# One hybrid attention and linear-attention layer on eight cores: bias lines stored once, and the small constants packed into two transfers

## The chip, the cores and the metric

The kernel runs on the 8 cores of one Trainium2 chip, all with the same program. No core exchanges data with another. Each core owns 256 of the 2048 token rows and writes them to its own output; whatever it needs of earlier rows it computes again from the input. The metric is device time in microseconds (us) of the slowest core. The engines are called as in the profile: PE is TensorE (PEld is its weight load), DVE is VectorE, ACT is ScalarE, POOL is GpSimd and SP is SyncE, which here only issues DMAs. L464 is line 464 of the kernel before.

## What is computed

The reference is one decoder layer with two kinds of heads side by side. All projections come from one matrix, the token mixing is half windowed attention with a learned sink and a relative-position bias (T5 buckets), half gated linear attention (GLA), and a final norm follows. Cut to what matters here:

```python
h = rmsnorm(x, norm_gain)
q_a, k_a, v_a, z_a, q_g, k_g, v_g, z_g, r_g = split(h @ w_in)       # 1024 x 2832

# windowed attention: 8 heads of 64, 2 kv heads, blocks of 128 queries x 256 keys
dist = qi[:, None] + 128 - ci[None, :]
in_window = (dist >= 0) & (dist < 128)
bias = rel_bias[t5_causal_bucket(dist)]                             # 32 buckets x 8 heads
scores = where(in_window & key_exists, q @ k.T / 8 + bias, -1e30)
m = maximum(max(scores), sink)
p = exp(scores - m);  attn = (p / (sum(p) + exp(sink - m))) @ v * silu(z_a)

# GLA: 4 heads, keys of 64, values of 128, a decay for each key column
gk = log_sigmoid(r_g @ w_gate_up + b_gate) / 16                     # cumulated over the sequence
state = exp(gk) * state + k^T v;  o = q @ state                     # done in chunks in the reference
gla = rmsnorm(o, gla_norm_gain) * silu(z_g)

out = rmsnorm(x + concat([attn, gla]) @ w_out, final_norm_gain)
```

The bias depends on query and key only through their distance, so a head has one line of numbers: 128 distances inside the window, and a very negative number on either side. Row p of the 128 x 256 bias tile of a head is that line, read from a place that moves by one element from row to row.

## The kernel before, in words

Every fp32 matrix operand is split into a high and a low fp32r part, and each product is three matmuls. ACT writes the high part (a copy with the norm gain as scale), and DVE subtracts it for the low part.

The program has two stages. The first is a loop over 8 pairs (`q` = 0 to 7) of 128-row token tiles: the core's own 256 rows are pair 0, and the 14 tiles after them are earlier rows, or zeros. For each tile PE computes the GLA keys and the 16 gate columns (L1465), their transposes (L1475), the gate (L1484), sums of log decays over later rows (L1493 to L1503), and for tiles 2 to 15 it accumulates the products of decayed keys and x in four PSUM banks (L1519), which carry the state that reaches the core's own rows. Between these, ACT and DVE split the weights of the second stage piece by piece. The second stage projects the core's own rows with seven weight groups of 1024 x 512 (L1541), makes the scores (L1655), the softmax and both mixings, and multiplies by w_out.

All order is written out by hand, engine by engine, with semaphores. SP issues every DMA in one list, on one hardware queue (q1). A weight piece is 512 KB and goes through one of two buffers, `w_raw[:, n % 2]`; `load_w` (L464) waits on `w_lo` until DVE has read the piece before the last. The input tiles go through three buffers (`xt_raw`, transposed, L442) and four (`x_raw`, L455).

The small constants: `gain_col` (norm_gain, 8 values for each partition) is the first DMA of all (L466), and ACT waits for it ahead of its first split. `up_raw` takes three copies of w_gate_up (16 x 256) and of the row b_gate in six DMAs (L478, L479), after POOL has cleared it; ACT waits for all six before it goes on to input tile 3. `rel_t`, `sink`, `gla_gain_col` and `pen` are four more DMAs (L486 to L491), for which POOL waits.

The bias: POOL writes `line` (8 partitions, one for each head, by 384) with 32 small additions, one for each run of equal buckets (L614), eight in each of the turns `q` = 0 to 3. At the end of turn `q` = 4, SP stores the line of each head 128 times over to DRAM, `bias_lines` of 8 x 128 x 384 (L510). After the first stage eight loads (L518) read it with 3 * 128 - 1 elements between rows, which shifts the line by one from row to row; POOL adds `pen` (whether earlier keys exist) to the first 128 columns (L661), and DVE adds the bias to the scores (L1241). After the scores of the first tile, eight loads of half the size bring the first 128 columns back without `pen`.

Of the kernel before, what the change touches and what calls it, by code (L numbers as in the profile page):

```python
# [20 lines left out]
F32 = mybir.dt.float32  # L21
# [86 lines left out]
def hybrid_block(nc, xt, x, halo, w_kr, w_groups, norm_gain, w_gate_up, b_gate, rel_bias, sinks, gla_norm_gain,  # L108
                 final_norm_gain, out):
    line_dram = nc.dram_tensor("bias_lines", (AH, P, 3 * P), F32)  # L110
    runs = bucket_runs()

    with ExitStack() as ctx:
# [13 lines left out]
        gain_col = sb("gain_col", [P, KT])  # L127
        gla_gain_col = sb("gla_gain_col", [P, 1])
        pen = sb("pen", [P, 1])
# [6 lines left out]
        sink = sb("sink", [P, AH])  # L136
# [32 lines left out]
        with ExitStack() as scope:  # L169
# [28 lines left out]
            rel_t = s1("rel_t", [AH, NUM_BUCKETS])  # L198
# [53 lines left out]
        gain_loaded = sem("gain_loaded")  # L252
        const_loaded = sem("const_loaded")
        up_loaded = sem("up_loaded")
        up_cleared = sem("up_cleared")
# [114 lines left out]
        def w_gain(g, kt):  # L370
# [3 lines left out]
            return gla_gain_col[:, 0:1] if kt >= HALF else 1.0  # L374
# [58 lines left out]
        N_UP = 6  # L433
        WARM_UP = 24

        with nc.Block() as block:
            @block.sync
            def _(sp):
# [18 lines left out]
                def load_w(g, kt):  # L457
                    n = w_piece(g, kt)
                    if g == G_KR:
# [6 lines left out]
                sp.dma_start(gain_col[:], norm_gain.rearrange("l (k p) -> (l p) k", p=P),  # L466
                             allow_slow_non_contiguous=True).then_inc(gain_loaded, 16)
# [1404 lines left out]
```

## Time and profile before

| what | value |
|---|---|
| median of 3 runs | 277.66 us (276.55 to 277.78) |
| the profiled execution: span of its slowest core (core 1) | 275.1 us |
| spans of the 8 cores | 269.4 to 275.1 us |
| PE busy | 227.7 us (83% of the span) |
| DVE, ACT, POOL busy | 170.8, 148.5, 79.3 us |
| moved by DMA | 38.71 MB, mean 141 GB/s |

The span runs from the first to the last instruction of a core. The profile gives no other time for its own execution; what a run's time has around the span is therefore read as the median less the span, 277.66 - 275.1 = 2.6 us. In the rows further down, "idle before <-" tells how long an engine stood still before an instruction and what ended it, and an SPq row is the time in which SP issued a DMA, not the transfer. A row merges neighbouring instructions of one line.

### The profile page before, as it was taken

What the parts mean: (1) busy time and instruction counts of PE and PEld (TensorE: products, weight loads), DVE (VectorE), ACT (ScalarE), POOL (GpSimd) and SP (SyncE); (2) the same over time, 40 slices, a digit from 0 to 9 for tenths busy, and PEclk for the clock granted to TensorE, in tenths of its full rate; (3) what the DMA queues carried; (4) which work ended last, traced back from release to release, by engine and by line L of the source; (5) the groups of instructions that cost most, each with busy time, mean ns of one, the idle gap of its engine ahead of it and who ended that gap; (6) DMA issues with size and microseconds to landing.
All of it is one profiled execution on the core that took longest, in us unless ns stands there. A gap on an engine that the chain in (4) does not pass through costs nothing.

```text
span 275.1 us, 4959 instructions; the slowest of 8 cores (269.4 to 275.1 us)
## 1 busy us (share of the span) xinstructions
PE 227.7 (83%) x1424; PEld 201.1 (73%) x1424; DVE 170.8 (62%) x290; ACT 148.5 (54%) x297; POOL 79.3 (29%) x140
## 2 busy tenths in 40 slices
PE   4695967898989999800399999989999999999990
PEld 4684966797978899800398899867998676788890
DVE  0642557869696989600478785454999766576423
ACT  3644754677483858100556445166694987467221
POOL 3012256949476535200152000030000124231101
PEclk9899799999999999975579999999999999999996
DMA  5989687474747445664500424755364250558011
GB/s 89 286 207 239 217 251 263 107 274 102 210 156 226 152 113 88 118 96 71 204 4 5 150 39 139 177 179 157 89 163 135 76 152 4 150 119 262 6 76 76
DMA packets 15823, 38.71 MB, mean 141 GB/s; under 512 B 3203, under 2 KB 7094, under 8 KB 15670
## 3 DMA queue, kind: packets, MB, share of 16 engines
q1 hardware_dynamic: 15798, 38.41, 51.0%
q8 instruction: 12, 0.20, 0.3%
q14 instruction: 13, 0.11, 0.1%
HBM read 35.78 MB, written 2.62 MB: 140 GB/s over the span
## 4 chain that ended last, share of the span: by engine, by line
PE 52%; DMA 20%; POOL 8%; SPq 6%; issue 5%; DVE 4%; ACT 3%; POOLq 0%; DVEq 0%; ACTq 0%
PE acc L1541 26%; DMA w_raw<-w_groups 11%; PE m_bank L1519 8%; DMA xt_raw<-xt 8%; POOL line L614 3%; PE m_bank L1585 2%; PE m_bank L1568 2%; SPq L455 2%; PE m_bank L1655 1%; PE sfx L1674 1%; PE m_bank L1635 1%; PE m_bank L1634 1%; POOL tot L600 1%; PE sfx L1703 1%; PE acc L1703 1%
## 5 line engine op out<-in xcount | busy, mean ns | idle before, releaser
L1541 PE MATMUL acc<-w_slot,xt_own 128*128 128x512 f32 x240 | 59.1, 397 | 1.2 <-ACT vb L939 1.2
L1541 PEld LDWEIGHTS acc<-w_slot,xt_own 128*128 128x128 f32 x240 | 44.0, 189 | 11.4 <-issue 2.5
L1519 PE MATMUL m_bank<-kw_s,x_s 128*128 128x256 f32 x336 | 46.1, 294 | 3.3 <-DVE kw_s L1113 3.2
L1519 PEld LDWEIGHTS m_bank<-kw_s,x_s 128*128 128x128 f32 x336 | 43.6, 201 | 4.8 <-issue 4.7
L414 ACT ACTIVATE w_slot<-w_raw,gain_col 128x512 fp32r<-128x512 f32 x40 | 26.4, 719 | 37.6 <-DMA w_raw<-w_groups 37.6
L424 DVE SCALAR_TENSOR_TENSOR w_slot<-w_raw,gain_col,w_slot 128x512 fp32r<-128x512 f32 x40 | 28.0, 745 | 30.1 <-ACT w_slot L414 30.0
L1465 PE MATMUL acc<-wkr,xt_s 128*128 128x272 f32 x240 | 33.2, 291 | 3.6 <-DVE xt_s L1022 2.8
L1465 PEld LDWEIGHTS acc<-wkr,xt_s 128*128 128x128 f32 x240 | 31.0, 188 | 4.8 <-issue 4.7
L573 POOL TENSOR_SCALAR ms<-ss 128x1 f32<-128x1 f32 x16 | 3.9, 243 | 74.4 <-ACT junk L711 74.1
L1484 PE MATMUL g_bank<-up_s,r_t 128*128 128x256 f32 x14 | 3.4, 327 | 21.3 <-DVE r_t L1153 21.3
L1022 DVE TENSOR_TENSOR xt_s<-xt_raw,xt_s 128x1024 fp32r<-128x1024 f32 x13 | 16.6, 1281 | 5.9 <-ACT xt_s L698 5.6
L1042 DVE TENSOR_TENSOR x_s<-x_raw,x_s 128x1024 fp32r<-128x1024 f32 x14 | 19.4, 1386 | 0.5
L711 ACT ACTIVATE junk<-x_raw 128x1024 bf16<-128x1024 f32 x16 | 16.8, 1050 | 3.6 <-DMA x_raw<-x 3.6
L1484 PEld LDWEIGHTS g_bank<-up_s,r_t 128*128 128x128 f32 x14 | 2.3, 206 | 22.0 <-issue 22.0
L1541 PE MATMUL acc<-w_slot,mix_t 128*128 128x512 f32 x72 | 17.1, 395 | 0.0
L614 POOL TENSOR_SCALAR line<-zline,rel_t 8x1 f32<-8x1 f32 (+11 forms) x32 | 16.4, 541 | 0.0
L1541 PEld LDWEIGHTS acc<-w_slot,mix_t 128*128 128x128 f32 x72 | 13.5, 188 | 3.1
L698 ACT ACTIVATE xt_s<-xt_raw 128x1024 fp32r<-128x1024 f32 x11 | 11.6, 1051 | 6.1 <-DMA xt_raw<-xt 6.1
L1465 PE MATMUL m_bank<-wkr,xt_s 128*128 128x272 f32 x72 | 11.3, 317 | 1.7 <-DVE xt_s L1022 1.7
L639 POOL TENSOR_TENSOR gate_s<-z_s,rden 128x512 f32<-128x512 f32 x2 | 2.4, 1197 | 35.7 <-ACT z_s L881 35.7
L576 POOL TENSOR_TENSOR rstd<-ms,neg_half 128x1 f32<-128x1 f32 x16 | 11.4, 713 | 2.7 <-POOL ms L573 0.5
L1465 PEld LDWEIGHTS m_bank<-wkr,xt_s 128*128 128x128 f32 x72 | 10.6, 214 | 1.9 <-issue 1.9
(204 smaller groups left out, 404.5 us busy)
## 6 DMA issues: line engine op xcount, KB each, us to landing
w_raw<-w_groups SPq DMA_DIRECT2D x28, 512.0 KB, 4.7
x_raw<-x SPq DMA_DIRECT2D x16, 512.0 KB, 7.1
xt_raw<-xt SPq DMA_DIRECT2D x14, 512.0 KB, 7.8
bias_lines<-line SPq DMA_DIRECT2D x1, 1536.0 KB
xt_raw<-xt SPq DMA_DIRECT2D x4, 256.0 KB, 6.6
bias<-bias_lines SPq DMA_DIRECT2D x8, 128.0 KB, 3.2
y<-x SPq DMA_DIRECT2D x1, 1024.0 KB, 8.6
out<-probs_t SPq DMA_DIRECT2D x2, 320.0 KB, 2.2
```

Source lines behind the costliest of these rows:

```text
L414: nc.scalar.activation(w_home(g)[:, 0, kt, :], w_raw_at(g, kt), ACT.Copy, scale=w_gain(g, kt)).then_inc(w_hi, 1)
L424: nc.vector.scalar_tensor_tensor(out=w_home(g)[:, 1, kt, :], in0=w_raw_at(g, kt), scalar=w_gain(g, kt), in1=w_home(g)[:, 0, kt, :].bitcast ...
L576: nc.gpsimd.tensor_tensor(rstd[:, cols], ms[:, cols], neg_half[:, 0:1], ALU.pow)\
L614: nc.gpsimd.tensor_scalar(line[:, a:b], zline[:, 0:b - a], rel_t[:, k:k + 1], None, ALU.add).then_inc(line_set, 1)
L698: nc.scalar.activation(xt_split(i)[:, 0], xt_raw[:, i % 3], ACT.Copy).then_inc(xt_hi, 1)
L711: nc.scalar.activation(junk[:], x_raw[:, i % 4, :], ACT.Square, accum_out=ss[:, i:i + 1]).then_inc(ss_ready, 1)
L1022: nc.vector.tensor_tensor(xt_split(i)[:, 1], xt_raw[:, i % 3], xt_split(i)[:, 0].bitcast(F32), ALU.subtract).then_inc(xt_lo, 1)
L1042: nc.vector.tensor_tensor(x_s[:, i % 2, 1, :], x_raw[:, i % 4, :], x_s[:, i % 2, 0, :].bitcast(F32), ALU.subtract).then_inc(x_lo, 1)
L1465: last = nc.tensor.matmul(dst, src[:, a, kt, :], wkr[:, w, kt, :], start=(kt == 0 and n == 0), stop=(kt == KT - 1 and n == 2))
L1484: last = nc.tensor.matmul(g_bank[:, n * 2 * P:(n + 1) * 2 * P], a, b, start=True, stop=True)
L1519: last = nc.tensor.matmul(m_bank[kt // 2][:, kt % 2 * GKW:kt % 2 * GKW + GKW], x_s[:, s, a, kt * P:(kt + 1) * P], kw_s[:, w, s, :], start= ...
L1541: last = nc.tensor.matmul(acc[b][:, :], src, w_home(g)[:, w, kt, :], start=(kt == 0 and n == 0), stop=(kt == KT - 1 and n == 2))
```

## The change

Four things are done.

1. `bias_lines` has one line for each head, (8, 384), and the store writes it once. The line is laid down the other way round (`bucket_runs` starts at column 127 with distance 0 and goes up). Row p of the load starts at element p: the step over the partitions is +1 where it was 383, and both have 256 (or 128) elements in a row. The tile in SBUF thus has its columns reversed; POOL adds `pen` to columns 128 to 255, the second set of loads fills these, and DVE reads the bias with step -1.
2. norm_gain, gla_norm_gain, the halo penalty, the sinks and the transposed rel_bias are put by the host in one array of 128 x 50, loaded by one DMA, the first of all. Its columns take the place of the five tiles. ACT waits for it where it waited for `gain_col`, POOL where it waited for the four.
3. The host also lays out `up` (128 x 256, zeros included). One DMA loads it, behind input tile 3 and x tile 1 where the six DMAs stood ahead of them. POOL's clearing of `up_raw` and SP's wait for it go.
4. The 32 additions that write `line` stay 32, eight for each turn, with the short runs first.

```diff
@@ bucket_runs
-    for j in range(P, 2 * P):
-        b = bucket(2 * P - 1 - j)
+    for j in range(P - 1, 2 * P - 1):
+        b = bucket(j - (P - 1))
@@ hybrid_block
-    line_dram = nc.dram_tensor("bias_lines", (AH, P, 3 * P), F32)
+    line_dram = nc.dram_tensor("bias_lines", (AH, 3 * P), F32)
@@ SP
-                sp.dma_start(gain_col[:], norm_gain.rearrange("l (k p) -> (l p) k", p=P),
-                             allow_slow_non_contiguous=True).then_inc(gain_loaded, 16)
+                sp.dma_start(const[:], consts).then_inc(const_loaded, 16)
...
                 load_x(0)
-                sp.wait_ge(up_cleared, 1)
-                for c in range(3):
-                    sp.dma_start(up_raw[32 * c:32 * c + GR, :], w_gate_up[0]).then_inc(up_loaded, 16)
-                    sp.dma_start(up_raw[32 * c + GR:32 * c + GR + 1, :], b_gate).then_inc(up_loaded, 16)
                 load_xt(3)
                 load_x(1)
+                sp.dma_start(up_raw[:], up).then_inc(up_loaded, 16)
                 load_xt(4)
                 load_x(2)
                 load_xt(5)
                 load_x(3)
-                sp.dma_start(rel_t[:], rel_bias.rearrange("b h -> h b"),
-                             allow_slow_non_contiguous=True).then_inc(const_loaded, 16)
-                sp.dma_start(sink[:], sinks[0].partition_broadcast(P)).then_inc(const_loaded, 16)
-                sp.dma_start(gla_gain_col[:], gla_norm_gain.rearrange("l v -> v l"),
-                             allow_slow_non_contiguous=True).then_inc(const_loaded, 16)
-                sp.dma_start(pen[:], halo).then_inc(const_loaded, 16)
...
-                        sp.dma_start(line_dram.ap(), line[:].unsqueeze(1).to_broadcast((AH, P, 3 * P)))\
-                          .then_inc(line_stored, 16)
+                        sp.dma_start(line_dram.ap(), line[:]).then_inc(line_stored, 16)
...
-                    sp.dma_start(bias[:, h, 0:cols],
-                                 bass.AP(line_dram, h * P * 3 * P + P - 1, [[3 * P - 1, P], [1, cols]]))\
+                    sp.dma_start(bias[:, h, first:2 * P],
+                                 bass.AP(line_dram, h * 3 * P + first, [[1, P], [1, 2 * P - first]]))\
@@ POOL
-                nc.gpsimd.memset(up_raw[:], 0.0).then_inc(up_cleared, 1)
...
-                        pool.wait_ge(const_loaded, 64)
+                        pool.wait_ge(const_loaded, 16)
...
-                nc.gpsimd.tensor_scalar(bias[:, :, 0:P], bias[:, :, 0:P], pen[:, 0:1], None, ALU.add)\
+                nc.gpsimd.tensor_scalar(bias[:, :, P:2 * P], bias[:, :, P:2 * P], pen, None, ALU.add)\
@@ ACT
-                act.wait_ge(gain_loaded, 16)
+                act.wait_ge(const_loaded, 16)
...
-                act.wait_ge(up_loaded, 16 * N_UP)
+                act.wait_ge(up_loaded, 16)
@@ DVE
-                                                bias[:, h:h + 2, :], ALU.add).then_inc(sc_drained[b], 1)
+                                                bias[:, h:h + 2, ::-1], ALU.add).then_inc(sc_drained[b], 1)
```

Only SP's list changes its order. At its start, from the first x tile to input tile 5, it was this (xt_raw and x_raw are the two forms of the input, up_raw the gate weights):

```order
L455 DMA x_raw<-x 128x1024
L478 DMA up_raw<-w_gate_up 16x256
L479 DMA up_raw<-b_gate 1x256
L478 DMA up_raw<-w_gate_up 16x256
L479 DMA up_raw<-b_gate 1x256
L478 DMA up_raw<-w_gate_up 16x256
L479 DMA up_raw<-b_gate 1x256
L442 DMA xt_raw<-xt 128x1024
L455 DMA x_raw<-x 128x1024
```

And now, of the same engine at the same place:

```order
L458 DMA x_raw<-x 128x1024
L445 DMA xt_raw<-xt 128x1024
L458 DMA x_raw<-x 128x1024
L480 DMA up_raw<-up 128x256
L445 DMA xt_raw<-xt 128x1024
L458 DMA x_raw<-x 128x1024
```

Six issues have become one, and it stands behind two transfers of 512 KB that it stood ahead of. At the end of turn 4, where the line is stored (bias_lines), SP's list was:

```order
L455 DMA x_raw<-x 128x1024 x2
L510 DMA bias_lines<-line 1024x1x384
L464 DMA w_raw<-w_groups 128x1024
L455 DMA x_raw<-x 128x1024 x2
L464 DMA w_raw<-w_groups 128x1024 x6
```

It is now:

```order
L458 DMA x_raw<-x 128x1024 x2
L503 DMA bias_lines<-line 8x384
L467 DMA w_raw<-w_groups 128x1024
L458 DMA x_raw<-x 128x1024 x2
L467 DMA w_raw<-w_groups 128x1024 x6
```

The store stays at its place and has 8 rows where it had 1024. What stands behind it is the same.

## Rows read from the trace of the kernel before

**Rows 1.** The page: busy tenths of PE, its clock and DMA, in 40 slices.
```profile
PE   4695967898989999800399999989999999999990
...
PEclk9899799999999999975579999999999999999996
DMA  5989687474747445664500424755364250558011
```

**Rows 2.** The waits: engine, line, what for: us in total, times, longest.
```profile
ACT w_slot L414 <- DMA w_raw<-w_groups: 39.5, 9, 20.8
```

**Rows 3.** The chain that ended last, 98 to 142 us: start, us, what.
```profile
100.35 31.55 DMA w_raw<-w_groups
...
141.26 2.80 PE acc L1541 x12
```

**Rows 4.** Instructions in order of time, 96 to 144 us: start, us, engine, line.
```profile
96.96 0.80 SPq L510 DMA_DIRECT2D bias_lines<-line  x1
...
102.27 3.04 PE L1519 MATMUL m_bank<-kw_s,x_s 128*128 128x256 f32 x24
...
107.06 7.67 SPq L455 DMA_DIRECT2D x_raw<-x  x2
...
113.12 1.40 DVE L424 SCALAR_TENSOR_TENSOR w_slot<-w_raw,gain_col,w_slot 128x512 fp32r<-128x512 f32 x2
...
114.76 1.68 PE L1519 MATMUL m_bank<-kw_s,x_s 128*128 128x256 f32 x12
...
135.41 0.77 PE L1484 MATMUL g_bank<-up_s,r_t 128*128 128x256 f32 x2 [18.98 <-DVE r_t L1153]
...
140.79 0.69 DVE L1093 TENSOR_TENSOR ls_s<-ls,ls_s 128x512 fp32r<-128x512 f32 x1
...
143.90 0.63 PE L1493 MATMUL sfx<-ls_s,later 128*128 128x512 f32 x2
```

**Rows 5.** Stretches: us, busy PE, PEld, DVE, ACT, POOL; clock, DMA share, GB/s.
```profile
2.00:3.00 1.00, 0.00 (x0) 0.00 (x0) 0.00 (x0) 0.33 (x1) 0.80 (x3) 1.00 0.26 2
30.00:35.00 5.00, 5.00 (x35) 5.00 (x34) 2.26 (x4) 2.79 (x5) 2.17 (x5) 0.81 0.48 153
122.00:130.00 8.00, 0.00 (x0) 0.00 (x0) 0.00 (x0) 0.00 (x0) 0.00 (x0) 0.50 0.46 55
190.00:216.00 26.00, 26.00 (x165) 22.12 (x165) 24.05 (x47) 18.02 (x42) 1.35 (x1) 1.00 0.52 138
250.00:251.00 1.00, 1.00 (x6) 0.82 (x5) 0.14 (x1) 0.91 (x3) 0.08 (x1) 1.00 0.94 348
```

**Rows 6.** The page: DMA issues, KB each, median us to landing.
```profile
w_raw<-w_groups SPq DMA_DIRECT2D x28, 512.0 KB, 4.7
x_raw<-x SPq DMA_DIRECT2D x16, 512.0 KB, 7.1
```

**Rows 7.** Instructions in order of time, 6 to 37 us.
```profile
9.36 1.51 SPq L478 DMA_DIRECT2D up_raw<-w_gate_up  x1
...
14.91 0.35 SPq L442 DMA_DIRECT2D xt_raw<-xt  x1
...
21.69 1.06 ACT L698 ACTIVATE xt_s<-xt_raw 128x1024 fp32r<-128x1024 f32 x1 [2.15 <-DMA xt_raw<-xt]
...
24.72 1.06 ACT L711 ACTIVATE junk<-x_raw 128x1024 bf16<-128x1024 f32 x1 [1.97 <-DMA x_raw<-x]
```

**Rows 8.** Instructions in order of time, 170 to 194 us.
```profile
170.28 4.55 SPq L518 DMA_DIRECT2D bias<-bias_lines  x8
...
178.20 2.88 POOL L661 TENSOR_SCALAR bias<-bias,pen 128x1024 f32<-128x1024 f32 x1 [31.31 <-DMA bias<-bias_lines]
...
180.22 1.34 ACT L414 ACTIVATE w_slot<-w_raw,gain_col 128x512 fp32r<-128x512 f32 x2 [7.17 <-DMA w_raw<-w_groups]
...
183.15 5.71 PE L1541 MATMUL acc<-w_slot,xt_own 128*128 128x512 f32 x24 [1.25 <-ACT vb L939]
```

**Rows 9.** Line L1241: ns min/median/max, first and last start us.
```profile
L1241 DVE TENSOR_TENSOR probs<-m_bank,bias x8: 680/682/691, 193.7 to 213.6; 128x512 f32<-128x512 f32 x8
```

More of the change, by code:

```diff
@@ L105, with hybrid_block @@
 SCALE_CUT = 5 * D // 8
-def hybrid_block(nc, xt, x, halo, w_kr, w_groups, norm_gain, w_gate_up, b_gate, rel_bias, sinks, gla_norm_gain,
-                 final_norm_gain, out):
-    line_dram = nc.dram_tensor("bias_lines", (AH, P, 3 * P), F32)
+CC_GAIN, CC_GLA, CC_PEN, CC_SINK, CC_REL = 0, KT, KT + 1, KT + 2, KT + 2 + AH
+CC = CC_REL + NUM_BUCKETS
+UP_COPIES = 3
+def hybrid_block(nc, xt, x, consts, up, w_kr, w_groups, final_norm_gain, out):
+    line_dram = nc.dram_tensor("bias_lines", (AH, 3 * P), F32)
     runs = bucket_runs()
@@ L126, in hybrid_block @@
         ident = sb("ident", [P, P])
-        gain_col = sb("gain_col", [P, KT])
-        gla_gain_col = sb("gla_gain_col", [P, 1])
-        pen = sb("pen", [P, 1])
+        const = sb("const", [P, CC])
+        gain_col, gla_gain_col = const[:, CC_GAIN:CC_GAIN + KT], const[:, CC_GLA:CC_GLA + 1]
+        pen, sink = const[:, CC_PEN:CC_PEN + 1], const[:, CC_SINK:CC_SINK + AH]
+        rel_t = const[0:AH, CC_REL:CC_REL + NUM_BUCKETS]
         neg_half = sb("neg_half", [P, GH])
@@ L373, in w_gain @@
                 return gain_col[:, kt:kt + 1]
-            return gla_gain_col[:, 0:1] if kt >= HALF else 1.0
+            return gla_gain_col if kt >= HALF else 1.0
         def w_piece(g, kt):
@@ L515, in _, with load_bias @@
                 prefix_done(sp)
-                def load_bias(h, cols, loaded):
-                    sp.dma_start(bias[:, h, 0:cols],
-                                 bass.AP(line_dram, h * P * 3 * P + P - 1, [[3 * P - 1, P], [1, cols]]))\
+                def load_bias(h, first, loaded):
+                    sp.dma_start(bias[:, h, first:2 * P],
+                                 bass.AP(line_dram, h * 3 * P + first, [[1, P], [1, 2 * P - first]]))\
                       .then_inc(loaded, 16)
                 for h in range(AH):
-                    load_bias(h, 2 * P, bias_loaded)
+                    load_bias(h, 0, bias_loaded)
                 for kt in range(0, KT, 2):
@@ L608, in _ @@
                     if q == 0:
[L609 removed]
+                        pool.wait_ge(const_loaded, 16)
                         pool.wait_ge(line_set, 2)
[L611 removed]
+                        nc.gpsimd.tensor_scalar(nsink[:], sink, -1.0, None, ALU.mult).then_inc(nsink_set, 1)
                     for a, b, k in runs[per_turn * q:per_turn * q + per_turn]:
@@ L1253, in bias_max @@
                         dve.wait_ge(nmx_ready, 2 * t + 2)
-                        nc.vector.tensor_tensor(sinkd[:, t], sink[:], nmx[:, t], ALU.add).then_inc(sinkd_ready, 1)
+                        nc.vector.tensor_tensor(sinkd[:, t], sink, nmx[:, t], ALU.add).then_inc(sinkd_ready, 1)
                 def denominators(t):
@@ L1823, in build_program @@
     out = nc.dram_tensor("out", (2, P, D), F32, kind="ExternalOutput").ap()
-    hybrid_block(nc, given("xt", (PAIRS, P, 2, KT, P)), given("x", (PAIRS, P, 2, D)), given("halo", (P, 1)),
-                 given("w_kr", (P, KT, KR)), given("w_groups", (7, P, KT, NW)), given("norm_gain", (1, D)),
-                 given("w_gate_up", (1, GR, GKW)), given("b_gate", (1, GKW)), given("rel_bias", (NUM_BUCKETS, AH)),
-                 given("sinks", (1, AH)), given("gla_norm_gain", (1, GV)), given("final_norm_gain", (D,)), out)
+    hybrid_block(nc, given("xt", (PAIRS, P, 2, KT, P)), given("x", (PAIRS, P, 2, D)), given("consts", (P, CC)),
+                 given("up", (P, GKW)), given("w_kr", (P, KT, KR)), given("w_groups", (7, P, KT, NW)),
+                 given("final_norm_gain", (D,)), out)
     return nc
@@ L1849, with on_partitions @@
               cols(C_ZA, AW), cols(C_ZG, GW), w_mix[:, :NW], w_mix[:, NW:]]
+    def on_partitions(v, n=1):
+        return np.asarray(v).reshape(n, P).T
+    consts = np.zeros((P, CC), np.float32)
+    consts[:, CC_GAIN:CC_GAIN + KT] = on_partitions(norm_gain, KT)
+    consts[:, CC_GLA:CC_GLA + 1] = on_partitions(gla_norm_gain)
+    consts[:, CC_SINK:CC_SINK + AH] = np.asarray(sinks).reshape(1, AH)
+    consts[:AH, CC_REL:CC_REL + NUM_BUCKETS] = np.asarray(rel_bias).T
+    up = np.zeros((P, GKW), np.float32)
+    for c in range(UP_COPIES):
+        up[32 * c:32 * c + GR] = np.asarray(w_gate_up)[0]
+        up[32 * c + GR] = np.asarray(b_gate)[0]
     shared = {
@@ L1864 @@
         tiles = tiles.reshape(PAIRS, 2, P, D)
+        own = consts.copy()
+        own[:, CC_PEN] = NEG if c == 0 else 0.0
         in_maps.append(shared | {
+            "consts": own,
             "x": np.ascontiguousarray(tiles.transpose(0, 2, 1, 3)),
             "xt": np.ascontiguousarray(tiles.reshape(PAIRS, 2, P, KT, P).transpose(0, 4, 1, 3, 2)),
-            "halo": np.full((P, 1), NEG if c == 0 else 0.0, np.float32),
         })
```

11 lines of the change are left out of this document (1 added, 10 removed).

## The prediction

> **What bounds the kernel now.** I read four views in this order. The page first [rows 1]: PE is busy 83% of the span, its digits are 8 or 9 nearly everywhere, but there are two slices of 0 and one of 3 about the middle (slices 18 to 20 of 6.9 us each, 117 to 138 us), and at the same place the granted clock goes down to 5. So this is a kernel bound by PE with one hole in it, and besides that some digits of 4 to 7 in the first 30 us, where the DMA digits are 8 and 9.
>
> Then the waits: the longest that ACT has is for a weight piece, and 20.8 us of its 39.5 us are one single wait [rows 2]. The chain of waits says which: one transfer of w_raw takes 31.55 us, from 100.35 to 131.9 us [rows 3]. The table of DMAs gives 4.7 us for the middle one of 28 such pieces [rows 6]. In order of time, what SP issued right ahead of it is the store of bias_lines, at 96.96 us [rows 4]. It holds 8 x 128 x 384 x 4 bytes = 1.57 MB, on the same queue. While PE and everything else stand still, the DMA share is 0.46 at 55 GB/s [rows 5]: about 7 or 8 of the 16 engines are busy, and 1.57 MB at 50 GB/s takes 31 us. The store is thus what the weight piece waits for, and nothing else moves then.
>
> The Trainium skill (DMA: Bandwidth & Descriptors, "Why a DMA increments its semaphore by 16 and not by 1") says that a DMA issued from SP runs on the largest number of engines up to 16 that divides the slowest dimension of both sides. Here that is 8, and the share of 0.46 agrees. By that rule the new store still runs on 8 engines, but with one row for each; a cure that kept 1024 rows on 16 engines would still take half of the 31 us.
>
> **Part 1: the store.** It shrinks from 1024 rows to 8 (12 KB), a transfer well below the smallest of the table. The piece issued at 100.35 us then lands after about 4.7 us [rows 6], at 105. ACT is free for it at 131.9 - 20.8 = 111.1 us [rows 2, 3], so it never waits. What is late next is worked out forward from there.
>
> - ACT splits the piece by 111.1 + 1.34 = 112.5 (1.34 for two halves, as in rows 8), squares x tile 14 until 113.7, and copies r_t when PE has transposed, at about 115.4.
> - DVE starts its low parts at 113.12 [rows 4]. It now has four, not two, at 0.70 each: until 115.9, then 0.4 for r_t, 116.3. PE has finished the work ahead at 114.76 + 1.68 = 116.4 [rows 4]. Both are ready together, so the gate matmul (L1484) starts at about 116.5; before it was 135.41.
> - From there to the sums over decays (L1493): the 24 state matmuls at full clock end 3.3 us after L1484 starts (0.25 for the gate, then 3.04) [rows 4], and 12 of L1541 take 2.80 [rows 3]. That is 122.6; before it was 143.90 [rows 4]. The difference is 21.3. About 19 of it is the wait, the rest is the 24 matmuls that ran at half clock after it (granted clock 0.50 [rows 5], the 1.2 GHz level, after an idle PE).
> - A second chain ends there too: the logarithms and splits of the gate on ACT and DVE, 140.79 + 0.69 - 135.41 = 6.1 us after L1484 starts [rows 4]. 116.5 + 6.1 = 122.6, the same, so it takes nothing away.
> - Can x tile 14 be late? It is issued at 107.06 [rows 4] and needed at 112.5, 5.4 us later. The median landing of x tiles is 7.1 us [rows 6], which counts those behind the busy queue of the start. With the queue empty I take that of a weight piece of the same size, 4.7, and it is in time; with 7.1 it costs 1.7 us.
>
> After 144 us PE is on the chain almost without a break, and each load there is released by a buffer, so it moves with the rest; the pieces that were landed during the hole (x tiles 14 and 15) are not needed sooner than they now come. I take -21.2, bounds -18 and -21.5.
>
> **Part 2: the loads of the bias.** Size and count are unchanged. They lie on the path: the first eight are issued from 170.3 on, a weight piece behind them holds ACT for 7.17 us until 180.22, and PE then stands still for 1.25 us until 183.15 [rows 8]. So each us that they gain or lose shows, up to 1.25 us of gain. No row shows loads whose 128 rows overlap nearly wholly. The nearest is gain_row, which gives one row of 4 KB to all 128 partitions: with it in the queue the rate is 348 GB/s [rows 5], so reading one place many times is not slow. I take 0, bounds -1.2 and +8 (a rival below). The second eight hide behind PE's work.
>
> DVE reads the bias with step -1 in 8 instructions of 682 ns for 512 elements [rows 9], a rate of one element at a time. I take no change; bounds 0 and +4 (below).
>
> **Part 3: the constants.** Three places in the first 45 us, where tiles are awaited from a busy queue.
>
> - The first DMA. In the us from 2 to 3 the queue has a share of 0.26 and 2 GB/s [rows 5]: packets of four bytes, 1024 of them. Now 128 rows of 200 bytes. Worth 0 to 0.8 us for the first weights.
> - up. SP needs 14.91 - 9.36 = 5.55 us to issue the six [rows 7] and holds back tile 3 by that, though the queue is mostly full anyway. Against it stands the new place: ACT takes tile 3 only after up, which now lands behind x tile 1. Before, tile 3 was taken at 21.69 and x tile 1 at 24.72, both waited for [rows 7]. If all loads come 2 to 3 us sooner the new order costs nothing; if only 0.5 us sooner, up lands about 24.7 - 0.5 + 0.4 and tile 3 is late by 2.9 us, of which PE's later idle stretches take back a part.
> - The four loads of constants. Behind them the share falls to 0.48 for 5 us (30 to 35) [rows 5], where the slices before had 8 and 7 tenths and more [rows 1]; a full queue would have done the same in 2.4 us. So 0 to 2.6 us for tiles 6 and 7, which PE awaits.
>
> The sum lies between -5 and +2; I take -2.0, since core 1, which sets the span, shows the slack most. The 32 additions on POOL are the same number and stay beside other work.
>
> **Sum.** 275.1 - 21.2 + 0 - 2.0 = 251.9 us of span. With 2.6 us around it, 254.5 us; the median of the runs less the same 23.2 us is the same number.
>
> **The rivals.**
>
> 1. The stall goes, but the head gives nothing, or loses to the new place of up. For: ACT's list is strict, and tile 3 stands behind the wait. Against: PE's idle stretches right after it. 277.7 - 21.2 + 1.5 = 258.0.
> 2. The overlapping reads are slow. The rows of one load all start within 508 bytes; were they served one after another, the eight loads, now landed 178.20 - 170.3 = 7.9 us after the first issue [rows 8], would take twice that and push the weight piece and PE by 8 us: 254.5 + 8 = 262.5. Against: the 348 GB/s with gain_row. The skill has a mechanism of this kind (same page, "Latency and other measured facts"): rows of all partitions that fall on the same memory channel halve the rate, seen there with large power-of-two steps; no run here shows it.
> 3. The same mechanism on the other side: the change is slower than before if it eats all 23.2 us, that is if 1.05 MB take 7.9 + 23.2 = 31 us, 34 GB/s or less. The scores would then wait for the bias as well. Only the old store was ever that slow (50 GB/s), and it went through 8 engines. At 30 GB/s: 35 - 7.9 = +27, so 281.6.
> 4. The reversed operand halves DVE's rate: 8 x 0.68 = 5.5 us more of DVE work between 193 and 214. DVE is busy 24.05 of 26 us there [rows 5], so 1.95 is hidden and about 3.5 reaches PE: 258.0.
> 5. The store isn't what held the piece, and the hole stays for another reason: then only the head is left, about 275.7. Against it is the share of 0.46 with all waits pointing to one transfer.
>
> **How the numbers follow.** The forecast 0.72 (its own range 251 to 258), rival 1 0.13, rival 2 0.05, rival 3 0.02, rival 4 0.06, rival 5 0.02. The low end, 250.5, is a head that gives its full 5 us (251.5) and the bias loads their 1.2. The high end is rivals 1 and 4 with 1 us over them, 259.0. 0.5% (1.4 us) is about what a measurement can tell here. Only rival 3 is slower (0.02); between lies next to nothing (0.01); faster is 0.97.
>
> **What would show it.** Right: one gate-to-gate step of about 15 us across 107 to 123 us with no wait of ACT for w_raw over 2 us there; no slice of PE at 0 and no clock of 5 in the middle; w_raw landing in at most 8 us everywhere; L1241 at 0.68 us; the first bias landing within 8 us of its issue. In the head: the first L1493 of core 1 comes about 2 us sooner than before. Wrong: PE at 0 in any slice but the last; a wait of POOL's bias addition that ends over 10 us after the first bias load is issued; tile 3 taken by ACT later than 23 us, with the first L1493 no sooner than before.

## The result, and the profile after

| | before | after |
|---|---|---|
| median of the runs | 277.26 us (276.55 to 277.78) | 260.88 us (258.26 to 262.95) |
| ratio of the two | | 0.939, interval 0.932 to 0.945 |
| a second comparison, more runs | 277.11 us | 260.90 us; 0.943, interval 0.938 to 0.948 |

The change saves 16.4 us where 23.2 were forecast. 260.9 us lies 1.9 us above the range of 250.5 to 259.0. The direction and the largest term held. Of the smaller terms one had the wrong sign (the constants), one was put at nothing and cost time (the loads of the bias), and one was left out (the step behind the hole). Runs in which the cores of one die had a lower granted clock and took longer are in the medians, but not in the ratios or in the mean spans further down.

The page of the kernel after (a run of 258.3 us, span 256.7, its slowest core is core 4), the digits that answer to [rows 1]:

```profile
PE 224.7 (88%) x1424; PEld 197.3 (77%) x1424; DVE 171.3 (67%) x290; ACT 148.8 (58%) x297; POOL 81.3 (32%) x139
...
PE   4687947697979999999899999599999999999990
...
PEclk9799999999999999999999999799999999999996
DMA  5999993395984634243050538352663220466022
...
HBM read 35.87 MB, written 1.06 MB: 144 GB/s over the span
```

The two slices of 0 and the clock of 5 are gone. What is new is a 5 in PE's row with a clock of 7 under it, in slice 26 (160 to 167 us), and PE digits of 4, 7 and 6 in slices 6 to 8, where before there were 6, 7 and 8. These two places are the constants and the loads of the bias.

In order of time, the step that held the hole before [rows 4], now at 107 to 123 us (start, us, engine, line):

```profile
103.66 5.86 SPq L458 DMA_DIRECT2D x_raw<-x  x2
...
108.21 2.56 ACT L418 ACTIVATE w_slot<-w_raw,const 128x512 fp32r<-128x512 f32 x4
...
111.53 2.73 DVE L428 SCALAR_TENSOR_TENSOR w_slot<-w_raw,const,w_slot 128x512 fp32r<-128x512 f32 x4
...
114.85 0.48 PE L1475 MATMUL g_bank<-up_s,r_t 128*128 128x256 f32 x2
115.05 2.93 PEld L1510 LDWEIGHTS m_bank<-kw_s,x_s 128*128 128x128 f32 x24
115.16 3.03 PE L1510 MATMUL m_bank<-kw_s,x_s 128*128 128x256 f32 x24
...
120.83 0.63 PE L1484 MATMUL sfx<-ls_s,later 128*128 128x512 f32 x2
```

The gate matmul (now L1475) no longer waits for r_t, and the 24 state matmuls behind it take 3.03 us at full clock.

To compare kernels I cut each core's span at marks that exist in all of them: the first matmul of each step's suffix sum (L1493 before, L1484 after), and the first matmul of the output (L1703, L1694). "Head" is the time to the first suffix sum, "tail" that from the last one to the output. Each number is the median of the 8 cores of one profiled run, in us:

| kernel | head | 4 steps | step with the hole | next step | tail | rest |
|---|---|---|---|---|---|---|
| before | 42.3 | 60.5 | 36.3 | 13.8 | 105.9 | 12.2 |
| after | 45.1 | 60.6 | 14.6 | 14.6 | 107.6 | 12.1 |

So 21.6 us come from the hole; 0.9 are given back in the step behind it, 1.7 in the tail, and, in this one pair of profiled runs, 2.8 in the head.

The place of the 1.7 us, core 4 of the kernel after, which answers to [rows 8]:

```profile
148.24 3.79 SPq L510 DMA_DIRECT2D bias<-bias_lines  x8
...
152.13 17.53 SPq L467 DMA_DIRECT2D w_raw<-w_groups  x5
...
159.01 2.87 POOL L652 TENSOR_SCALAR bias<-bias,const 128x1024 f32<-128x1024 f32 x1 [34.49 <-DMA bias<-bias_lines]
160.19 1.34 ACT L418 ACTIVATE w_slot<-w_raw,const 128x512 fp32r<-128x512 f32 x2 [9.09 <-DMA w_raw<-w_groups]
...
163.11 7.34 PE L1532 MATMUL acc<-w_slot,xt_own 128*128 128x512 f32 x24 [3.21 <-ACT vb L930]
```

The eight loads land 159.01 - 148.24 = 10.8 us after the first is issued, not 7.9. The weight piece behind them holds ACT 9.09 us, not 7.17, and PE stands 3.21 us, not 1.25. Then the same 24 matmuls, 5.71 us before, take 7.34.

These two numbers make the whole tail. On each of the 16 cores of the two kernels, the tail less this wait of PE, and less what the 24 matmuls take over 5.7 us, is 104.2 us. The second number doesn't follow from the first alone. Core 1 of the kernel after waits nearly as long as core 4, and keeps its clock (the matmuls of core 1, then the stretch from their start on core 1 and on core 4, in the columns of [rows 5]):

```profile
164.52 5.73 PE L1532 MATMUL acc<-w_slot,xt_own 128*128 128x512 f32 x24 [3.10 <-ACT vb L930]
```

```profile
164.50:171.70 7.20, 7.18 (x34) 5.95 (x35) 3.09 (x5) 4.25 (x8) 0.00 (x0) 1.00 0.59 152
```

```profile
163.10:170.50 7.40, 7.39 (x26) 5.93 (x27) 3.09 (x5) 2.91 (x5) 0.00 (x0) 0.77 0.52 146
```

Of the eight cores of the kernel after, cores 1, 2 and 3 keep a clock of 1.00 after waits of 3.10 to 3.62 us, and cores 0, 4 and 5 fall below it after 2.89 to 3.21 us. One core of the kernel before, core 7, also lost its 1.6 us here, after a wait of 2.10 us.

The place of the 2.8 us, core 3 of the kernel after:

```profile
12.04 0.57 SPq L480 DMA_DIRECT2D up_raw<-up  x1
...
24.14 0.42 ACT L749 ACTIVATE up_s<-up_raw 128x256 fp32r<-128x256 f32 x1 [5.54 <-DMA up_raw<-up]
24.46 1.04 ACT L689 ACTIVATE xt_s<-xt_raw 128x1024 fp32r<-128x1024 f32 x1
...
26.97 3.06 PE L1456 MATMUL m_bank<-wkr,xt_s 128*128 128x272 f32 x12 [5.00 <-DVE xt_s L1013]
```

up lands 12 us after its issue, ACT stands 5.54 us for it, and transposed tile 3 (the xt_s row) starts without a wait of its own: it had been there. PE waits 5 us, and its next 12 matmuls take 3.06 us, at a granted clock of 0.50, where 12 take 1.75 at full clock. The queue is full all the while (the columns of [rows 5]; the last three are clock, DMA share, GB/s):

```profile
10.00:24.00 14.00, 10.39 (x72) 9.31 (x72) 5.87 (x10) 6.31 (x12) 1.16 (x4) 1.00 0.99 239
```

### The profile page after: what moved, and what is told of

It reads as the page before. It is cut to its first block, busy times and chain, and to the rows that moved or that the text cites. A ratio compares the mean times of both kernels' runs of the same rounds, so it can differ in the third digit from the quotient of the medians.

```text
span 256.7 us, 4948 instructions; the slowest of 8 cores (250.7 to 256.7 us)
## 1 busy us (share of the span) xinstructions
PE 224.7 (88%) x1424; PEld 197.3 (77%) x1424; DVE 171.3 (67%) x290; ACT 148.8 (58%) x297; POOL 81.3 (32%) x139
## 4 chain that ended last, share of the span: by engine, by line
PE 47%; DMA 15%; POOL 12%; issue 9%; DVE 7%; ACT 4%; SPq 4%; POOLq 0%; ACTq 0%; DVEq 0%
PE acc L1532 23%; DMA x_raw<-x 8%; PE m_bank L1510 7%; POOL line L605 5%; DMA xt_raw<-xt 4%; DMA w_raw<-w_groups 3%; PE m_bank L1576 2%; POOL rstd L567 2%; PE m_bank L1559 2%; DVE x_s L1033 2%; PE m_bank L1646 2%; PE sfx L1665 1%; SPq L510 1%; PE m_bank L1626 1%; PE m_bank L1625 1%
## 5 line engine op out<-in xcount | busy, mean ns | idle before, releaser
L1532 PE MATMUL acc<-w_slot,xt_own 128*128 128x512 f32 x240 | 60.8, 405 | 3.2 <-ACT vb L930 3.2
L1510 PE MATMUL m_bank<-kw_s,x_s 128*128 128x256 f32 x336 | 43.9, 285 | 5.2 <-DVE kw_s L1104 5.2
L1510 PEld LDWEIGHTS m_bank<-kw_s,x_s 128*128 128x128 f32 x336 | 41.3, 191 | 6.7 <-issue 6.6
L428 DVE SCALAR_TENSOR_TENSOR w_slot<-w_raw,const,w_slot 128x512 fp32r<-128x512 f32 x48 | 34.9, 773 | 14.9 <-ACT w_slot L418 14.7
L418 ACT ACTIVATE w_slot<-w_raw,const 128x512 fp32r<-128x512 f32 x46 | 30.2, 721 | 19.7 <-DMA w_raw<-w_groups 19.6
L702 ACT ACTIVATE junk<-x_raw 128x1024 bf16<-128x1024 f32 x16 | 16.8, 1051 | 7.6 <-DMA x_raw<-x 7.6
L605 POOL TENSOR_SCALAR line<-zline,const 8x1 f32<-8x1 f32 (+11 forms) x32 | 20.0, 654 | 0.0
L652 POOL TENSOR_SCALAR bias<-bias,const 128x1024 f32<-128x1024 f32 x1 | 2.9, 2872 | 34.5 <-DMA bias<-bias_lines 34.5
L716 ACT ACTIVATE kx<-acc,rr 128x256 f32<-128x256 f32 x10 | 4.8, 477 | 11.6 <-DVE r_s L1043 11.4
L1456 PE MATMUL m_bank<-wkr,xt_s 128*128 128x272 f32 x72 | 9.9, 292 | 1.7 <-DVE xt_s L1013 1.7
L1094 DVE TENSOR_TENSOR kx<-kx,e_w 128x256 f32<-128x256 f32 x14 | 9.6, 721 | 1.9 <-ACT e_w L762 1.9
```

The lines of the kernel that those rows point to most:

```text
L418: nc.scalar.activation(w_home(g)[:, 0, kt, :], w_raw_at(g, kt), ACT.Copy, scale=w_gain(g, kt)).then_inc(w_hi, 1)
L428: nc.vector.scalar_tensor_tensor(out=w_home(g)[:, 1, kt, :], in0=w_raw_at(g, kt), scalar=w_gain(g, kt), in1=w_home(g)[:, 0, kt, :].bitcast ...
L605: nc.gpsimd.tensor_scalar(line[:, a:b], zline[:, 0:b - a], rel_t[:, k:k + 1], None, ALU.add).then_inc(line_set, 1)
L702: nc.scalar.activation(junk[:], x_raw[:, i % 4, :], ACT.Square, accum_out=ss[:, i:i + 1]).then_inc(ss_ready, 1)
L1094: nc.vector.tensor_tensor(keys[:, s], keys[:, s], e_w[:, s], ALU.mult).then_inc(kw_ready, 1)
L1456: last = nc.tensor.matmul(dst, src[:, a, kt, :], wkr[:, w, kt, :], start=(kt == 0 and n == 0), stop=(kt == KT - 1 and n == 2))
```

## The experiments

Two theories for the missing 6.8 us. A: they are lost in two separate places, each by what one edit did to a queue: the packed up now stands behind x tile 1 while ACT takes it ahead of tile 3; and the bias loads, whose 128 rows now start 4 bytes apart, land more slowly, which pushes the weight piece behind them. B: nothing of the kind; the head and the tail scatter from run to run, and the hole's slack is all that came back.

For head terms one profiled run isn't enough: in one run of the kernel after, the cores' heads lie between 41.3 and 48.2 us. So beside the marks I give the span of the median core, as the mean over the runs of a kernel (3 to 10) with its standard error, against the kernel before on the same chip. "Tail" remains a number of the profiled run; it repeats well. The twelve runs in one table; the three groups ran on three chips (before: 271.8, 273.3, 272.7 us):

| kernel | median of runs | ratio (interval) | span against before | head | tail |
|---|---|---|---|---|---|
| e1 store only | 258.5 | 0.932 (0.925 to 0.939) | -17.3 +- 0.4 | 42.9 | 109.3 |
| e2 constants only | 278.7 | 1.009 (1.005 to 1.012) | +2.2 +- 0.4 | 45.0 | 104.9 |
| e3 up ahead | 258.1 | 0.928 (0.918 to 0.938) | -18.2 +- 0.8 | 45.3 | 108.5 |
| e4 weight piece first | 254.3 | 0.915 (0.907 to 0.923) | -21.1 +- 0.6 | 44.6 | 103.95 |
| e9 store + piece first | 254.9 | 0.917 (0.912 to 0.922) | -22.8 +- 0.5 | 45.7 | 103.9 |
| e8 up ahead + piece first | 255.0 | 0.916 (0.913 to 0.920) | -22.5 +- 0.5 | 46.1 | 103.9 |
| e10 six small up + piece first | 254.6 | 0.917 (0.913 to 0.921) | -22.2 +- 0.5 | 45.2 | 103.95 |
| e7 long first + piece first | 255.9 | 0.920 (0.916 to 0.923) | -20.8 +- 0.5 | 46.5 | 104.0 |
| e11 after again | 260.9 | 0.943 (0.938 to 0.948) | -15.9 +- 0.4 | 44.6 | 108.9 |
| e12 piece first again | 255.6 | 0.924 (0.920 to 0.928) | -20.6 +- 0.4 | 46.1 | 103.95 |
| e5 bias rows apart | 258.7 | 0.936 (0.931 to 0.941) | -18.4 +- 0.5 | 46.4 | 105.8 |
| e6 bias rows together | 259.9 | 0.937 (0.933 to 0.942) | -17.0 +- 0.5 | 45.5 | 107.4 |

### One half of the change at a time: e1 and e2

e1 is the kernel before with the edits to the bias lines and nothing else; e2 is the kernel after with those edits undone:

```diff
 e2 against after
-    line_dram = nc.dram_tensor("bias_lines", (AH, 3 * P), F32)
+    line_dram = nc.dram_tensor("bias_lines", (AH, P, 3 * P), F32)
...
-                sp.dma_start(line_dram.ap(), line[:]).then_inc(line_stored, 16)
+                sp.dma_start(line_dram.ap(), line[:].unsqueeze(1).to_broadcast((AH, P, 3 * P))).then_inc(line_stored, 16)
```

> The kernel before with only the bias part of the change (one line for each head stored once, overlapping reads, reversed columns); the ten small loads stay as they were. Theory A (the head lost time because the gate weights 'up' now land behind two more tiles; the reads of the bias lost time because their rows overlap): the first sum over decays (first matmul of the sfx sums) comes at about 42.5 us in the median core as before, not at 45; the step that had the hole takes 14.6 us; the stretch from the last such sum to the last output half takes about 107.5; total about 258 us. Rival B (the head is late for a reason of the bias part, such as the short additions on POOL coming first): first sum at 45, total about 261.

> The kernel after with the bias part as before (store of 1024 rows, reads 383 elements apart, columns not reversed); only the packing of the constants is left. Theory A: first sum over decays at about 45 us in the median core, so slower than before by about 2.5: 280 us; the hole of some 36 us stays, the stretch after the last sum takes 105.9. Rival B: the packing costs nothing, 277 us or less, first sum at 42.

The store alone saves 17.3 us, more than both together (15.9, e11 on another chip). The constants alone cost 2.2 +- 0.4 us, over ten runs each: small, but the interval of their ratio, 1.005 to 1.012, doesn't reach 1. The two add up: -17.3 + 2.2 = -15.1, where both together measured -15.9 +- 0.4. e1's parts are 14.6 for the step of the hole, 14.6 for the next, and a tail of 109.3: of its 21.6 us it gives back 0.9 and 3.4. e2 keeps the hole (36.8), its next step of 13.7 and a tail of 104.9. So the 0.9 and the tail belong to the bias edits, and the cost of e2, of which the head shows 2.6, to the packing. The tail of e1 was expected at 107.5 us and is 1.8 longer.

### The place of up: e3, e8, e10, and their base e7

```diff
 e3 against after
                 load_x(0)
+                sp.dma_start(up_raw[:], up).then_inc(up_loaded, 16)
                 load_xt(3)
                 load_x(1)
-                sp.dma_start(up_raw[:], up).then_inc(up_loaded, 16)
```

> The kernel after with the one load of 'up' issued ahead of input tile 3 and x tile 1, where the six stood. Theory A: ACT's wait for it goes (2 to 3.6 us of waiting in the profiled run), the first sum over decays comes at 42 to 43 us in the median core, total about 258 us. Rival B: first sum still at 45, total 261.

With up ahead, ACT converts it at 18.3 us (middle core) and not at 23.1. Yet the profiled head stayed at 45.3, and transposed tile 7 was now awaited, in five of the eight cores for 1.2 to 2.6 us. By that run alone the place of up would only move the wait (rival C in the expectations below). The spans over runs said -18.2 +- 0.8, which within its error is e1's figure: no cost of the packing left. To settle it I removed the tail's scatter first (next section) and ran four kernels whose median tails agree within 0.1 us, so that their spans differ by what comes ahead of the tail: the head and the four steps behind it.

```diff
 e8 is e3 with the weight piece first. e10 against e8:
-                sp.dma_start(up_raw[:], up).then_inc(up_loaded, 16)
+                sp.wait_ge(up_cleared, 1)
+                for c in range(3):
+                    sp.dma_start(up_raw[32 * c:32 * c + GR, :], up[32 * c:32 * c + GR]).then_inc(up_loaded, 16)
+                    sp.dma_start(up_raw[32 * c + GR:32 * c + GR + 1, :], up[32 * c + GR:32 * c + GR + 1]).then_inc(up_loaded, 16)
...
 e7 against after with the weight piece first:
-    runs = bucket_runs()
+    runs = bucket_runs()[::-1]
```

> The kernel before with its bias part changed (one stored set of lines, reads with step +1, reversed operand), the small loads left as they were, and the first piece of the z_attention weight group issued ahead of the bias loads. Theory A (packing the constants costs time in the head, and the first weight piece behind the bias loads costs it in the tail; the two add up): head to the first suffix sum 42.5 to 43 us, tail from the last suffix sum to the output 103.9 to 104.5, time 251 to 253 us, ratio 0.905 to 0.912. Rival B (the head's 2 to 3 us between the packed and unpacked kernels are the scatter of single profiles): head 44.5 to 45, time 254, ratio 0.915 as with the packed constants.

> The kernel after with the packed up transfer issued where the six small loads were (ahead of the loads of transposed tile 3) and the first z_attention piece ahead of the bias loads. Theory A, where the place of up is what the packing lost: the scalar engine converts up at 18 to 19 us instead of 23, the head ends at 42.5 to 43, tail 104, time 252 us. Rival C (the place of up only moves the wait: with up early, the transposed tile 7 lands late, as the earlier run with up ahead alone showed at 39.9 us): head 44.5 to 45.5, time 254 to 255.

> Constants in one transfer, but up in six small transfers at the old place (52 KB instead of 128 KB, with GpSimd's clearing of the tile), first z_attention piece ahead of the bias loads. If the head's loss lies in up's transfer (its place or its 128 KB), the head is back at 42.5 to 43 us and the time at 251 to 253. If it lies in the other constants (the four small loads at 21 to 24 us gone, so that the x loads follow the transposed tiles at once and compete with them), the head stays at 44.5 to 45.5 and the time at 254 to 255.

> The kernel after with the first z_attention piece ahead of the bias loads, and the additions that set the bias line on GpSimd in the opposite order, the wide buckets first as in the kernel before. If GpSimd's eight additions between the rstd of two steps (6.2 us at 35 to 41 us in the kernel after) hold up the head, it changes: first suffix sum 1 us or more away from 45 us, and the time with it. If they are cover only: head 44.5 to 45.5, time 254 us, ratio 0.913 to 0.917.

The profiled heads of e9, e8 and e10 (45.7, 46.1, 45.2) missed every expectation of mine that was put as a head of 42.5 to 43. Their times, 254.9, 255.0 and 254.6 us, lie on the side of the rivals too, where theory A had 251 to 253. e7 (head 46.5, 255.9 us, 0.920) lies a little outside what was expected of it (44.5 to 45.5, 254 us, 0.913 to 0.917). Those levels were set by e4's 254.3 us, three runs on another chip, as the figure with the cost of the packing in it; on the chip of these four, e7 is that base. The spans over five or six runs each separate the kernels: 250.5, 250.8 and 251.1 +- 0.3 for the unpacked loads, the packed up at the old place and the six small loads at the old place; 252.5 +- 0.4 for e7, the only one of the four with up behind x tile 1. The difference between e7 and e8 is 1.7 +- 0.5 us. The profiled runs show it once one looks past the head: the fifth suffix sum, where the hole was, starts at 107.8 us in e7 and at 106.0, 105.7 and 106.2 in e8, e9 and e10 (middle core). e7 differs from e8 by the order of POOL's additions too; but e4 and e12, with the additions in the order of the kernel after and up at its place, are at -21.1 and -20.6 where e7 is at -20.8, so that order is worth nothing I can see. That comparison goes across three chips, each against its own kernel before. On one chip, e2 has up late, the additions as in the kernel before, and costs 2.2. What the packing lost is thus the place of up: not its 128 KB (e8 against e10, 0.3 +- 0.4), and not the four small loads (e10 against e9, 0.5 +- 0.4).

How it looks, core 3 of e7 and core 3 of e8:

```profile
19.86 3.26 PE L1457 MATMUL m_bank<-wkr,xt_halo 128*128 128x272 f32 x24 [0.45 <-DVE xt_halo L1014]
...
25.43 0.42 ACT L750 ACTIVATE up_s<-up_raw 128x256 fp32r<-128x256 f32 x1 [5.68 <-DMA up_raw<-up]
...
28.27 2.15 PE L1457 MATMUL m_bank<-wkr,xt_s 128*128 128x272 f32 x8 [5.15 <-DVE xt_s L1014]
```

```profile
19.21 0.40 ACT L750 ACTIVATE up_s<-up_raw 128x256 fp32r<-128x256 f32 x1
...
22.06 1.06 ACT L690 ACTIVATE xt_s<-xt_raw 128x1024 fp32r<-128x1024 f32 x1 [2.45 <-DMA xt_raw<-xt]
...
24.59 1.74 PE L1457 MATMUL m_bank<-wkr,xt_s 128*128 128x272 f32 x12 [1.93 <-DVE xt_s L1014]
```

(e7's last row is cut off at 30 us; all 12 matmuls take 3.06 us, at a granted clock of 0.50, where e8's run at 1.00.) In e7 the wait of 5.68 us for up takes the place of one of 2.45 for the tile. PE comes to the tile 3.7 us later. On this core 0.8 us of that is left at the first suffix sum (47.63 against 46.87 us), since e8's PE waits 3.03 us for a later tile just ahead of it and e7's only 0.39, and 2.1 us at the fifth (108.22 against 106.17).

### The weight piece ahead of the bias loads: e4, e12, e9

```diff
 e4 against after
                 for kt in range(0, KT, 2):
                     load_w(G_Q, kt)
+                load_w(G_ZA, 0)
                 sp.wait_ge(line_stored, 16)
                 prefix_done(sp)
...
-                for kt in range(0, KT, 2):
+                for kt in range(2, KT, 2):
                     load_w(G_ZA, kt)
```

> The kernel after with the first piece of the fourth weight group (za) issued ahead of the eight loads of the bias, not behind them. Theory A: ACT's wait of 9 us for that piece goes, PE's wait of 3 us ahead of the q projection goes, the stretch from the last sum over decays to the last output half takes 104.5 to 105.5 instead of 107.6, total about 258.5 us. Rival C: the piece is late for want of a free buffer, and the stretch stays at 107; or the second piece then holds PE up instead.

> The kernel after with the first z_attention piece ahead of the bias loads, as before, now beside the kernel after on one chip. If the bias loads' slower landing is what the tail lost: tail 103.9 to 104, median span 3 to 4.5 us below the kernel after. If it was the earlier chip: less than 2.

The tail is 103.95 us on nearly every core, where in the kernel after it lies between 105.0 and 110.6 (e11). Beside e11 on one chip the span falls by 256.8 - 252.1 = 4.7 +- 0.4 us. That is more than was expected: e4 should have come to 258.5 us and came to 254.3, with a tail shorter than the kernel before has (105.9), as it removes the wait ahead of these matmuls and not only its growth. The bias loads themselves don't land sooner: in e12 the first eight are there 12.0 us (middle core) after the first issue, in e11 10.4. Nothing waits for them then: on core 3 POOL's addition starts at 161 us and the first read of the bias (L1233) at 171.5. Core 3 of e12:

```profile
149.57 4.42 SPq L511 DMA_DIRECT2D bias<-bias_lines  x8
...
155.50 11.17 PE L1533 MATMUL acc<-w_slot,xt_own 128*128 128x512 f32 x48
...
161.34 2.88 POOL L653 TENSOR_SCALAR bias<-bias,const 128x1024 f32<-128x1024 f32 x1 [35.50 <-DMA bias<-bias_lines]
162.52 1.34 ACT L418 ACTIVATE w_slot<-w_raw,const 128x512 fp32r<-128x512 f32 x2 [4.98 <-DMA w_raw<-w_groups]
```

The 24 matmuls of [rows 8] are here the second half of a row of 48 that runs through.

### Rows apart and rows together: e5 and e6

> The kernel after, unchanged, beside the others of this comparison. Median core's span 255.5 to 257.5 us, that is 16 to 17.5 below the kernel before; tail 107 to 108.5. It is the base for the three others.

Both read the bias from the weight groups, an input, in place of the stored lines, so the scores get weights as bias. The step between rows differs, and with it how far the eight loads spread: 1.57 MB in e5, 12 KB in e6.

```diff
 e5 against after (e6: [[1, P], ...] in place of [[383, P], ...])
-                                 bass.AP(line_dram, h * 3 * P + first, [[1, P], [1, 2 * P - first]]))
+                                 bass.AP(w_groups.tensor, h * 383 * P + first + P - 1, [[383, P], [1, 2 * P - first]]))
```

> The kernel after, but the bias loads read rows that lie 383 numbers apart, as the kernel before did, out of the stored weight groups (the scores then get weights as bias; all times and sizes of the loads stay). Theory R (rows that overlap, 4 bytes apart in one 1.5 KB line, land more slowly than rows that lie apart): loads land in 2.3 to 2.8 us as in the kernel before, the first q-projection wait is back at about 1.3, tail 105 to 106, median span 1.5 to 3 us below the kernel after. Rival T (the rows don't matter; the loads are slower because other traffic now meets them): landing 3 to 5 us and tail 107 to 109 as in the kernel after.

> The same with rows 4 bytes apart, read out of the weight groups too: the control of the other, which changes the place read from but not the pattern. Both theories expect landing 3 to 5 us and tail 107 to 109 as in the kernel after; if it comes out at 105 to 106 the tensor read from (written at the time by the kernel, or an input) is what matters and not the distance of the rows.

From the first issue to POOL's addition, middle of the cores: 7.9 us with rows apart (7.4 to 9.2), exactly that of the kernel before; 9.3 with rows together (7.8 to 10.9); 10.4 and 10.6 in the two profiles of the kernel after (7.9 to 12.2). The landing of a single load, which the expectations speak of, separates them less: the middle core has 2.8 us before, 3.2 in e5, where 2.3 to 2.8 was expected, 4.1 in e6 and 3.6 in the kernel after. The tail with rows apart is 105.8, that of the kernel before (105.9). The spans: 254.3, 255.7 and 256.8 us, +- 0.4. Rows apart are 2.5 +- 0.5 us faster than the kernel after and 1.5 +- 0.6 faster than their own control. So the pattern of the reads, rows 4 bytes apart and all within 12 KB, explains 1.5 +- 0.6 of the 2.5 us. Whether it is the distance of the rows or the small region they share isn't separated. The last us, between reading an input and reading lines that the kernel has stored, I haven't tested further and leave open. Core 3 of e5, then core 3 of e6:

```profile
148.63 4.38 SPq L510 DMA_DIRECT2D bias<-w_groups  x8
...
156.17 2.87 POOL L652 TENSOR_SCALAR bias<-bias,const 128x1024 f32<-128x1024 f32 x1 [31.25 <-DMA bias<-w_groups]
159.11 1.34 ACT L418 ACTIVATE w_slot<-w_raw,const 128x512 fp32r<-128x512 f32 x2 [6.97 <-DMA w_raw<-w_groups]
...
162.03 5.73 PE L1532 MATMUL acc<-w_slot,xt_own 128*128 128x512 f32 x24 [1.74 <-ACT vb L930]
```

```profile
148.80 3.64 SPq L510 DMA_DIRECT2D bias<-w_groups  x8
...
159.72 2.87 POOL L652 TENSOR_SCALAR bias<-bias,const 128x1024 f32<-128x1024 f32 x1 [34.64 <-DMA bias<-w_groups]
160.90 1.33 ACT L418 ACTIVATE w_slot<-w_raw,const 128x512 fp32r<-128x512 f32 x2 [9.35 <-DMA w_raw<-w_groups]
...
163.81 7.20 PE L1532 MATMUL acc<-w_slot,xt_own 128*128 128x512 f32 x24 [3.36 <-ACT vb L930]
```

Issued at the same time within 0.2 us, the loads end 3.4 us apart (7.54 against 10.92 us after the issue). PE starts 1.8 us later and ends 3.3 us later. The rest is the clock. The stretches from the start of these matmuls on, e5 and then e6 (us, busy PE, PEld, DVE, ACT, POOL; granted clock, DMA share, GB/s):

```profile
162.00:169.20 7.20, 7.17 (x34) 5.95 (x35) 3.12 (x5) 4.24 (x8) 0.00 (x0) 1.00 0.69 151
```

```profile
163.80:171.00 7.20, 7.19 (x26) 5.76 (x27) 3.10 (x5) 2.90 (x5) 0.00 (x0) 0.78 0.61 164
```

After a wait of 1.74 us the clock stays at 1.00 (the 2.4 GHz level). After one of 3.36 it is 0.78 over the next 7.2 us, a mixture of the two levels, and 24 matmuls take 7.20 us and not 5.73. Four of e6's eight cores lose this, after waits of 2.54 to 3.36 us, and one of e5's, after 2.32; the others, with waits of 0.46 to 2.26, don't.

## Why the prediction was right and wrong, point by point

- **What bounds the kernel, and the store.** Right. -21.2 was forecast for the step of the hole, 36.3 to 14.6 is -21.6 (bounds -18 and -21.5, so a tenth beyond). ACT has no wait for w_raw there, and x tile 14 is in time, as with the 4.7 us taken for it. Rival 5 fell.
- **What the sum left out: +0.9.** Rows and chain behind the hole were said to move with the rest. The step behind it takes 14.6 us now, where it took 13.8. e1 shows the same 14.6 and e2, which keeps the hole, 13.7. The time is a wait of PE for DVE's kw_s (core 1 before, then core 4 after):

```profile
148.16 1.66 PE L1519 MATMUL m_bank<-kw_s,x_s 128*128 128x256 f32 x12
```

```profile
126.13 1.67 PE L1510 MATMUL m_bank<-kw_s,x_s 128*128 128x256 f32 x12 [1.17 <-DVE kw_s L1104]
```

That ACT and DVE were ahead of PE because it had stood still is my reading; I haven't followed it further back.

- **The loads of the bias: 0 taken, bounds -1.2 and +8.** This step of the prediction failed, by my choice between far ends. The tail is 1.7 us longer in the first profile and 3.0 and 3.4 in e11 and e1. The row that I went by, 348 GB/s with gain_row in the queue, was one load of 0.5 MB among large ones; it says nothing of eight loads whose rows start 4 bytes apart. Rival 2 had the mechanism (loads slow, weight piece late, PE late) and a size of +8, since it doubled the 7.9 us; it was a factor of 1.2 to 1.3. It had 5% and stood as an alternative to the forecast, where a part of it should have stood in the sum. The Trainium skill (DMA: Bandwidth & Descriptors, "Latency and other measured facts"), which the rival named, has a rate that halves where the rows lie a large power of two apart, and calls memory channels an inference. In this case loads with rows 4 bytes apart take 9.3 us against 7.9. Whether memory channels are the reason here no run shows.
- **The price of a longer wait of PE.** The working counted the landing us for us. On core 4, where the wait is 3.21 us and was 1.25 on core 1 before, the clock costs another 1.6 us (7.34 - 5.71); three of the eight cores of the kernel after pay it, and three with waits as long don't. That a clock falls after PE has stood still was in the trace of before at the hole (granted 0.50) and I used it there, though not here.
- **The constants: -2.0 taken, bounds -5 and +2.** This is the step that failed most, by 4.2 us and with the wrong sign: +2.2 +- 0.4 by e2. The first DMA gave 0.2 us at most (the first weights are taken at 5.65 and not 5.85, middle core, but e11, the same kernel, has 5.85 too), at the low end of 0 to 0.8. The four small loads gave nothing (e10 is 0.5 +- 0.4 slower than e9), though 0 to 2.6 had been read out of a DMA share of 0.48. (The slices ahead of that stretch have 9, 8 and 9 tenths, not 8 and 7; the price doesn't use them.) The new place of up cost 1.7 +- 0.5 (e7 against e8). Its mechanism stood in the working, "tile 3 is late by 2.9 us", and was set against a gain of 2 to 3 us in all loads that no row showed. Rival 1 named it, at 258.0 us and 13%. I had also leaned on core 1, which sets the span of the profiled run: its head was 48.0 us where the middle core's was 42.3. That was core 1's in that run and not the kernel's.
- **The step -1 read.** Right, nothing: the row that answers to [rows 9] is the one below. Rival 4 fell.

```profile
L1232 DVE TENSOR_TENSOR probs<-m_bank,bias x8: 681/682/692, 175.3 to 195.2; 128x512 f32<-128x512 f32 x8
```

- **What would show it wrong.** Two of the three signs came: the bias addition starts 10.8 us after the first issue (10 was the limit), and tile 3 is taken at 24.46 on core 3, with its first suffix sum at 46.8 where it was 42.3. On core 1, the one I had named, tile 3 is taken at 24.86, yet the first suffix sum comes at 47.15 and not 48.0: sooner, though by 0.9 and not 2.
- **The sum again, with measured terms.** -21.6 + 0.9 + 2.2 (e2) + 1.7 to 3.0 (tail) = -16.8 to -15.5, where -15.9 +- 0.4 was measured. The terms come from single profiles but for e2's, so the agreement is no closer than about 1 us. Rivals 1 and 2 were treated as excluding each other and the forecast. They came together, each in part, and the range reached only to one of them at a time.

Keeping both halves of the change with up at its old place, and the weight piece ahead of the bias loads (e8), gives 255.0 us, 5.9 below the kernel after, on another chip; against the kernel before on their own chips it is -22.5 and -15.9. e9, with the small constants unpacked, gives the same 254.9: the packing as such shows no gain.

## What to carry to other kernels

When a load moves in a queue, price it at the engine that takes it: where that engine's list is strict, the moved load stands between it and every tile behind, however small it is. When a forecast cancels a known loss against a gain, ask for the row of the gain. And read a head that is bound by a shared queue from many runs and all cores, never from the slowest core of one; a late tile can also cost its time behind the mark at which the head is said to end.

## What was not expected of the hardware

- Eight loads of 128 KB out of one input tensor end 9.3 us after the first issue with rows 4 bytes apart (12 KB in all), and 7.9 with rows 1532 bytes apart (1.57 MB in all; middle of 8 cores, one profiled run each).
- A tail that varied by 5.6 us between the cores (105.0 to 110.6, e11) varied by 0.3 (e12) once one 512 KB piece was issued ahead of those loads.
- The granted clock after a wait of PE of about 3 us differed between cores of one run: 1.00 on cores 1, 2 and 3 of the kernel after (3.10 to 3.62 us), 0.76 or 0.77 on cores 0, 4 and 5 (2.89 to 3.21 us).
- A transfer of 128 KB took 12 us from issue to landing at 12 us of the span, with the DMA at a share of 0.99.
- In one kernel the cores' heads, which run the same work, lay 7 us apart (41.3 to 48.2 in e11).
